# Latent attention in the order turn, score, turn, score, with the division in the turning product

### What is the reference?

```python
def mla_prompt_attn(q_nope, q_rope, ckv, k_rope, w_uk, w_uv):
    k_nope = jnp.einsum('nsc,chd->nshd', ckv, w_uk)
    v = jnp.einsum('nsc,chd->nshd', ckv, w_uv)
    ...
        s = (jnp.einsum('nqhd,nshd->nhqs', qn_b, k_nope)
             + jnp.einsum('nqhr,nsr->nhqs', qr_b, k_rope)).astype(jnp.float32) * MLA_SCALE
        qpos = i * Q_BLOCK + jnp.arange(Q_BLOCK)
        s = jnp.where(kpos[None, :] <= qpos[:, None], s, NEG)
        p = jax.nn.softmax(s, axis=-1).astype(v.dtype)
        return jnp.einsum('nhqs,nshd->nqhd', p, v)
```

### What was edited?

Per unit the orders become: TensorE turn, score, turn, score; ScalarE two copies out, then the two exponentials; VectorE first maximum, then the division of the unit before, then the second maximum. The probabilities stay undivided: `normalise` writes two diagonal matrices, the identity times the first chunk's factor and times the inverse sum, and the turn is a matrix product with such a diagonal in the place of a transpose. ScalarE's `scaled` is gone. A group ends with four turns beside its four keys, and `values` of the first pair stands at the head of unit 6. The first group's values are emptied by VectorE, which also copies the latent rows and sets the states up between them; the early scores come after the values; `early_turn`, `early_latent` and `early_back` move into the units 0, 1 and 3, and the making of the output weights into VectorE's first slot.

```diff
@@ normalise (VectorE)
-                    V.tensor_tensor(first[:, q], shift[:, q], inv[:, q], ALU.mult).then_inc(r_done, 1)
-                    V.tensor_scalar(prob[C % 4][:, 0:n], prob[C % 4][:, 0:n], inv[:, q], None, ALU.mult).then_inc(p1_done, 1)
+                    V.tensor_scalar(diag[U % 2][:, 0, :], ident[:, :], shift[:, q], inv[:, q], ALU.mult, ALU.mult).then_inc(p_done, 1)
+                    V.tensor_scalar(diag[U % 2][:, 1, :], ident[:, :], inv[:, q], None, ALU.mult).then_inc(p_done, 1)
@@ scaled (ScalarE)
-                def scaled(U):
-                    act.wait_ge(r_done, U + 1)
-                    nc.scalar.activation(prob[2 * U % 4], prob[2 * U % 4], ACT.Copy, scale=first[:, U % 4:U % 4 + 1]).then_inc(p0_done, 1)
@@ turned (TensorE)
-                    pe.wait_ge(p1_done if c else p0_done, U + 1)
+                    pe.wait_ge(p_done, C + 1)
                     if C:
                         pe.wait_ge(v_done, C)
                     for b in range(n // P):
-                        mm = nc.tensor.transpose(bank[:, 2, b * P:(b + 1) * P], prob[C % 4][:, b * P:(b + 1) * P], ident[:, :])
+                        mm = MM(bank[:, 2, b * P:(b + 1) * P], prob[C % 4][:, b * P:(b + 1) * P], diag[U % 2][:, c, :], start=True, stop=True)
@@ TensorE, ahead of the groups
+                values_of_keys(0, range(4))
+                latent_turn(1)
+                values_of_keys(0, range(4, KB))
                 early_scores()
-                values_of_keys(0)
-                latent_turn(1)
+                inputs(0, 0)
                 page_scores([0])
-                early_turn()
-                early_latent()
-                inputs(0, 0)
@@ TensorE, units
                     for u in range(2 * HG):
+                        if u == 6:
+                            values(2 * g)
+                        if u >= 2:
+                            turned(U + u - 2, 0)
                         scores(U + u, 0)
                         if u >= 2:
                             turned(U + u - 2, 1)
                         scores(U + u, 1)
-                        if u == 5:
-                            values(2 * g)
-                        if u:
-                            turned(U + u - 1, 0)
                         for f in extra[g].get(u, ()):
                             f()
-                    for i, (q, c) in enumerate(((6, 1), (7, 0), (7, 1))):
+                    for i, (q, c) in enumerate(((6, 0), (6, 1), (7, 0), (7, 1))):
                         if g + 1 < NG:
                             keys(g + 1, i)
                         turned(U + q, c)
-                    if g + 1 < NG:
-                        keys(g + 1, 3)
@@ ScalarE, units
-                latents_out(0)
                 early_exp()
-                values_of_keys(0)
-                latents_out(1)
-                early_turned()
...
+                        if u >= 2:
+                            turned_out(U + u - 2, 0)
+                            turned_out(U + u - 2, 1)
+                        exponential(U + u, 0)
                         for f in ahead[g].get(u, ()):
                             f()
-                        exponential(U + u, 0)
-                        if u >= 2:
-                            turned_out(U + u - 2, 1)
                         exponential(U + u, 1)
-                        if u:
-                            turned_out(U + u - 1, 0)
-                        scaled(U + u)
@@ VectorE, ahead of the groups and units
+                latents_out(0)
+                for kb in range(KB):
+                    first_values(kb)
+                    if kb == 3:
+                        latents_out(1)
+                    if kb < PB:
+                        block_state(kb)
                 early_max()
-                states_setup()
...
                         maximum(U + u, 0)
-                        for f in between[3 * u]:
-                            f()
+                        if u:
+                            normalise(U + u - 1)
                         maximum(U + u, 1)
-                        for f in between[3 * u + 1]:
-                            f()
-                        normalise(U + u)
-                        for f in between[3 * u + 2]:
-                            f()
+                        for fs in between[3 * u:3 * u + 3]:
+                            for f in fs:
+                                f()
+                    normalise(U + 7)
```

More of the change, by code:

```diff
@@ L1215, in build @@
             sem("sample_" + n) for n in ("transposed", "values_out", "latent", "latent_T", "tensor"))
-        s_done, m_done, e_done, r_done, p0_done, p1_done, t_done, v_done, pv_done, o_out = (
-            sem("attn_" + n) for n in ("scores", "max", "exp", "inverse", "probs_first", "probs_second", "turned", "turned_out", "values", "outputs"))
+        s_done, m_done, e_done, p_done, t_done, v_done, pv_done, o_out = (
+            sem("attn_" + n) for n in ("scores", "max", "exp", "diagonals", "turned", "turned_out", "values", "outputs"))
         few_q5, early_sums = sem("early_queries"), [sem("early_" + n) for n in ("tensor", "scalar", "vector")]
@@ L1223, in build @@
         t_q = q_tiles.take("A" * 12)
-        kv_tiles = Tiles(bank, 2, sem, "kv_tile", "A")
+        kv_tiles = Tiles(bank, 2, sem, "kv_tile", "AD")
         t_k, t_v = [0] * NG, [0] * NG
@@ L1227, in build @@
             t_k[g] = kv_tiles.take("A" * HG)
-            t_v[g] = kv_tiles.take("A" * KB)
+            t_v[g] = kv_tiles.take(("A" if g else "D") * KB)
         UNITS = ((0, 1, 2), (3, 4, 5), (6, 7), ())
@@ L1253, in build @@
             wuk, tri = sb("w_uk", [P, 2, H * NOPE // 2]), sb("mla_mask", [P, P + 4])
-            tri_r, ident_r = sb("mla_mask_r", [P, P], F32R), sb("ident_r", [P, P], F32R)
+            tri_r, ident_r = nc.alloc_sbuf_tensor_at("sb_mla_mask_r", [P, P], F32R, offset=at_wuk + 4 * H * NOPE), sb("ident_r", [P, P], F32R)
             mxs, nms, sums = sb("chunk_max", [P, 8]), sb("chunk_neg_max", [P, 8]), sb("chunk_sums", [P, 8])
-            shift, inv, first, total = (sb("unit_" + n, [P, 4]) for n in ("shift", "inverse", "first", "total"))
+            shift, inv, total = (sb("unit_" + n, [P, 4]) for n in ("shift", "inverse", "total"))
+            diag1 = sb("inverse_diagonals", [P, 2, P])
             e_mx, e_nm, e_sum, e_inv = sb("early_max", [64, 3]), sb("early_neg_max", [64, 1]), sb("early_sums", [64, 3]), sb("early_inverse", [64, 1])
@@ L1267, in build @@
             e_prob, e_probT, e_lat45, e_q = flat_b[0:64, 0:6 * P], flat_b[:, 6 * P:9 * P], flat_b[:, 9 * P:13 * P], flat_b[:, 13 * P:14 * P]
-            e_out, e_qr, e_corner = flat_b[0:64, 14 * P:16 * P], flat_b[NOPE:ROWS, 14 * P:14 * P + 64], sb("early_corner", [P, 64])
+            e_out, e_qr, e_corner = flat_b[0:64, 14 * P:16 * P], flat_b[NOPE:ROWS, 14 * P:14 * P + 64], diag1[:, 0, 0:64]
+            diag = (zq.rearrange("p m t -> p (m t)")[:, 512:512 + 2 * P].rearrange("p (c q) -> p c q", c=2), diag1)
             lat_rows = [spare[:, k * KVL:(k + 1) * KVL] for k in range(4)] + [e_lat45[:, k * KVL:(k + 1) * KVL] for k in range(2)]
@@ L1447, in sample_out @@
                     pe.wait_ge(olT_done, 1)
-                    pe.wait_ge(early_dve, 4)
+                    pe.wait_ge(early_dve, 5)
                     for h in range(H):
@@ L1459, in latent_turn @@
                     if part:
-                        pe.wait_ge(early_act, 1)
+                        pe.wait_ge(early_dve, 1)
                     for k in range(4) if part == 0 else (4, 5):
@@ L1478, in early_turn @@
                 def early_turn():
-                    pe.wait_ge(early_act, 3)
+                    pe.wait_ge(early_act, 1)
                     for k in range(6):
@@ L1484, in early_latent @@
                 def early_latent():
-                    pe.wait_ge(early_act, 4)
+                    pe.wait_ge(early_act, 2)
                     for k in range(6):
@@ L1490, in early_back @@
                 def early_back():
-                    pe.wait_ge(early_dve, 3)
+                    pe.wait_ge(early_dve, 4)
                     for c in range(2):
@@ L1499, in inputs @@
                             pe.wait_ge(s5in, 64)
+                            pe.wait_ge(early_dve, 2)
                         if v:
@@ L1524, in scores @@
                     if u == 0 and c == 0:
-                        pe.wait_ge(kv_tiles.empty["A"], kv_tiles.rank[t_v[g] + KB - 1] + 1)
+                        pe.wait_ge(kv_tiles.empty["A" if g else "D"], kv_tiles.rank[t_v[g] + KB - 1] + 1)
                     if C >= 2:
@@ L1538, in turned, with values_of_keys @@
                     for b in range(n // P):
-                        mm = nc.tensor.transpose(bank[:, 2, b * P:(b + 1) * P], prob[C % 4][:, b * P:(b + 1) * P], ident[:, :])
+                        mm = MM(bank[:, 2, b * P:(b + 1) * P], prob[C % 4][:, b * P:(b + 1) * P], diag[U % 2][:, c, :], start=True, stop=True)
```

(49 more changed lines are left out.)

### What does the profiler show before the change?

One profiled execution on the slowest core, in us unless ns is written; L12 is line 12 of the kernel. 1 busy time (PEld: TensorE's weight loads), 2 busy tenths in 40 slices (PEclk: granted clock), 3 DMA queues, 4 the chain that ended last, 5 costly groups with the idle time before them and its releaser, 6 DMA issues. The chain is left out here.

```text
span 949.9 us, 15423 instructions; the slowest of 8 cores (928.1 to 949.9 us)
## 1 busy us (share of the span) xinstructions
PE 847.2 (89%) x6161; PEld 698.5 (74%) x6161; DVE 533.3 (56%) x1184; ACT 424.3 (45%) x824; POOL 257.9 (27%) x180
## 2 busy tenths in 40 slices
PE   3999999778997797687867999999999999999995
PEld 3988876444564453344536999999999878999995
DVE  3544686468728758813361569999744265444401
ACT  4658137634534455346651465555443134322201
POOL 0268510055504100031011645555655100000000
PEclk9999997767786897899878899999999999999998
DMA  8554561022202200143205654444455599587660
GB/s 239 151 145 95 161 177 25 0 66 69 66 23 79 76 3 1 46 136 132 100 1 147 201 178 174 179 180 164 133 179 184 161 314 291 184 293 264 204 216 23
DMA packets 41520, 129.58 MB, mean 136 GB/s; under 512 B 7268, under 2 KB 21572, under 8 KB 34440
## 3 DMA queue, kind: packets, MB, share of 16 engines
q1 hardware_dynamic: 35560, 110.75, 37.3%
q0 software_dynamic: 5888, 17.83, 6.3%
HBM read 126.96 MB, written 1.09 MB: 135 GB/s over the span
## 5 line engine op out<-in xcount | busy, mean ns | idle before, releaser
L212 POOL TENSOR_TENSOR sb_trunk_weights_lo<-sb_stream_raw,sb_trunk_weights_hi 128x1024 fp32r<-128x1024 f32 (+2 forms) x46 | 115.5, 2512 | 113.9 <-ACT sb_trunk_weights_hi L196 57.0
L196 ACT CAST sb_trunk_weights_hi<-sb_stream_raw 128x2048 fp32r<-128x2048 f32 (+2 forms) x44 | 72.8, 1655 | 71.7 <-PE ps_bank L223 56.6
L357 POOL DMA_INDIRECT sb_stream_raw<-cache_T,sb_page_rows x64 | 68.8, 1074 | 128.5 <-PE ps_bank L1411 114.4
L223 PE MATMUL ps_bank<-sb_trunk_h_lo,sb_trunk_weights_hi 128*128 128x262 f32 x352 | 100.6, 286 | 0.0
L221 PE MATMUL ps_bank<-sb_trunk_h_hi,sb_trunk_weights_lo 128*128 128x262 f32 x352 | 100.4, 285 | 0.0
L222 PE MATMUL ps_bank<-sb_trunk_h_hi,sb_trunk_weights_hi 128*128 128x262 f32 x352 | 100.2, 285 | 0.0
L1931 DVE TENSOR_REDUCE sb_chunk_max<-ps_bank 128x1 f32<-128x512 f32 x64 | 42.0, 656 | 100.6 <-PE ps_bank L1528 97.3
L1528 PE MATMUL ps_bank<-sb_s_powers,sb_queries 97*128 97x512 f32 (+1 forms) x128 | 77.5, 703 | 0.5 <-ACT sb_u_tokens L1671 0.5
L212 DVE TENSOR_TENSOR sb_trunk_weights_lo<-sb_stream_raw,sb_trunk_weights_hi 128x1024 fp32r<-128x1024 f32 (+2 forms) x46 | 52.5, 1141 | 44.1 <-ACT sb_trunk_weights_hi L196 39.8
L1539 PEld LDWEIGHTS ps_bank<-sb_ident,sb_turn_area 128*128 128x128 f32 x176 | 22.8, 161 | 60.9 <-issue 58.4
L221 PEld LDWEIGHTS ps_bank<-sb_trunk_h_hi,sb_trunk_weights_lo 128*128 128x128 f32 x352 | 66.7, 189 | 0.1
(11 more groups left out here) (477 smaller groups left out, 2204.0 us busy)
## 6 DMA issues: line engine op xcount, KB each, us to landing
sb_stream_raw<-f_w_gu SPq DMA_DIRECT2D x28, 1024.0 KB, 4.9
sb_stream_more<-f_w_gu SPq DMA_DIRECT2D x16, 1024.0 KB, 5.6
sb_stream_raw<-f_w_down SPq DMA_DIRECT2D x22, 704.0 KB, 4.5
sb_stream_more<-f_w_down SPq DMA_DIRECT2D x10, 704.0 KB, 5.3
sb_stream_raw<-e_w_out SPq DMA_DIRECT2D x8, 768.0 KB, 6.3
sb_stream_raw<-o_w_in SPq DMA_DIRECT2D x6, 1024.0 KB, 7.9
sb_w_out_swa<-o_w_out SPq DMA_DIRECT2D x8, 512.0 KB, 12.5
sb_x_chunk<-x SPq DMA_DIRECT2D x6, 512.0 KB, 9.6
```

Source lines behind the costliest of these rows:

```text
L196: self.nc.scalar.copy(self.hi[:, n % self.RING, 0:width], self.stream.raw[:, n % SLOTS, 0:width]).then_inc(self.hi_done, 1)
L212: where.tensor_tensor(self.lo[n % self.RING][:, cols], self.stream.raw[:, n % SLOTS, cols], self.hi[:, n % self.RING, cols].bitcast(F32), ...
L223: return self.nc.tensor.matmul(out, hi, x_lo, start=False, stop=stop)
L357: nc.gpsimd.indirect_dma_start(out=ck[:, n % PR, :], out_offset=None, in_=A["cache_T"], in_offset=bass.IndirectOffsetOnAxis(ap=idx[:, n:n ...
```

### What were the times without the change?

| what | us |
|---|---|
| median of 3 executions | 946.21 (944.3 to 951.51) |
| the profiled execution | 951.69 |
| its span, slowest core (the cores: 928.1 to 949.9) | 949.9 |
| TensorE busy in the span | 847.2 |
| VectorE busy | 533.3 |
| ScalarE busy | 424.3 |

### What happened to the run time?

New time over old: 1.0187, so slower.

The changed kernel is slower: 963.6 us median of 4 executions (961.83 to 967.4) against 945.25 us (943.54 to 951.51) of the kernel before beside it, a ratio of 1.0187 with a 95% interval of 1.0131 to 1.0243. The profiled execution took 967.4 us; its cores span 942.3 to 965.6 us. In some executions the four cores of one die run at a lower granted clock and take longer, and the times and means of this document leave such dies out.

A forecast was written before the change was run, and what follows sets the result against it. Neither TensorE nor VectorE, each busy some 33 of 40 us, was the bound: they wait for each other through ScalarE. The 6.6 us wait and 10 of 18.3 us, less about 3, made 14 of 946: 932 us, range 921 to 947.

The forecast's parts named there:

- The turning product costs what the transpose did: TensorE's turns in the units: a product with a diagonal should cost the same, from four products 0.69 us, four turns 0.79.
- The strongest way to the other side: Units: half-pace products, 240 turns at 0.1 to 0.15 us more, and bunched VectorE slots; about 958 us; slower by over 1%: 0.14.
- The waits for ScalarE go and 10 us of them are gained: TensorE before its turns: of 18.3 us lost to ScalarE's copies out of bank 2, 10 us counted as gained.
- The wait at the first values goes: TensorE before the first group's values, which ScalarE couldn't empty while making the table: the 6.6 us wait goes.
- VectorE's own work hardly changes: VectorE in each unit: a 0.487 us division and a small operation go, two diagonals of about 0.24 us each come.
- the extra turns: One more turn at each group's end; with the output weights inside the first unit, gives back about 3 us.

### Why was the prediction wrong?

The prediction was 932 us, 14 us faster; the kernel became 18 us slower, outside the range. Two terms of its sum were put at nothing and were not: a new wait of TensorE for VectorE, and the doubled price of the turn. The main cause of the outcome is the first, where VectorE's state work stands. This work has three slots in a unit; the change put all three behind the second maximum, and TensorE's fixed order waits for one piece of the first slot, the reading of the real state product, before it may go on to the next unit's turns and scores. That wait was 2.3 to 2.8 us in the kernel before and 25 to 30 us in the changed one. With the first slots alone put back behind the first maximum, everything else as changed, the wait fell from 27.7 to 11.9 us (means over the cores) and attention ended 18.5 us earlier. That kernel took 945.1 and 951.4 us beside 950.4 us of the kernel before, and the mean over its cores was 937.9 us where the changed kernel's was 950.4 us. The same slots moved behind the second maximum in the old order alone cost a factor of 1.0123. Which of the two costs is the larger depends on the order: in the old one the products alone cost a factor of 1.017.

Point by point:

- **The turning product costs what the transpose did: wrong, and the second cause.** The step read four products against the identity in 0.69 us and four turns in 0.79 us. The count at the end of a timeline's row counts instructions, and those four were two products (the code makes two, one for each half of the latent), each issued as two. At a granted clock of 1.00, eight instructions for four blocks take 1.13 us in the changed kernel where four took 0.63 us before (medians over all cores). With the transposes alone put back, and the division left out by that, the mean core took 943.7 us, 6.7 less, and attention ended 10.6 us earlier. The Trainium skill, in Perfetto Trace Analysis, section Transposes, says that a logical transpose should be a transpose and not a standard matmul, since transposes have logic of their own that skips the arithmetic. The trace agrees with the advice, with two instructions a block against one; the reason given for it shows in no run here.
- **The strongest way to the other side was named rightly and weighed too lightly.** It held both causes, half the pace of the products and the pieces bunched behind the second maximum, and gave 958 us; the chance of being slower by over 1% was put at 0.14. Each was decidable: the instruction count from the code beside the row, and the wait from the two orders side by side, `inputs(v, 1)` on TensorE against `real_part(v)` on VectorE.
- **The waits for ScalarE go and 10 us of them are gained: the first half right, the second wrong.** TensorE's 13.1 and 5.2 us before its turns fell to about 2 us (on four of the cores 3.6 to 4.7 us stand there besides, without a releaser in the profile). The 10 us didn't come off the time, because the same engine now waited for VectorE, for which the sum had no term. Even with both costs undone, the mean core is 7.9 us under the kernel before (930.7 against 938.6) and the slowest core about 4 us (945.6 and 946.2 against 950.4), not 14.
- **The wait at the first values goes: right, but its gain and what gives it back were both mis-sized.** The first score came 13.4 us earlier, not 6.6. The wait itself was 6.6 us on two cores and 8.2 us on six; another 3.9 us (core 3, 199.5 to 203.4 us before) are the turn and the product of the early queries, which the change only moved from ahead of the first score into the first two units. The first group then took 12.7 us longer. With the output weights alone put ahead of the groups it took 5.4 us less; I had counted 3 us for them and the extra turns together. With the transposes and the first slots both put back it took 61.6 us against 53.7 before. The output weights and the early products, 5.4 and 3.9 us, are about as much as that, so it looks like moved work and not a cost of the new order; no kernel took the early products out again.
- **VectorE's own work hardly changes: right.** Two diagonals of 0.36 and 0.29 us stand for 0.487 and 0.159 us; the estimate of 0.24 us each was low. Its wait of 7.6 us for exponentials fell to 1.1 us.

A long wait also slows what comes after it. The stretches around the first one in the changed kernel, core 7 (start:end, length, busy of TensorE, its weight loads, VectorE, ScalarE and GpSimd, granted clock, DMA):

```profile
181.00:184.00 3.00, 2.64 (x27) 1.41 (x15) 1.77 (x7) 1.86 (x6) 1.90 (x2) 1.00 0.18 49
184.00:190.00 6.00, 0.00 (x0) 0.00 (x0) 5.79 (x13) 0.90 (x5) 2.26 (x2) 0.61 0.23 66
190.00:199.00 9.00, 8.37 (x38) 4.09 (x39) 5.38 (x15) 2.11 (x6) 3.78 (x4) 0.50 0.19 56
199.00:215.00 16.00, 11.72 (x103) 7.52 (x101) 13.46 (x34) 6.00 (x15) 8.48 (x8) 0.93 0.23 68
```

TensorE stood still for the six microseconds after 184, and in the nine after that it was granted 0.50, the 1.2 GHz level of its two; four score instructions took 3.78 us there and 1.77 us ahead of the wait. After its wait of 4.53 us at 210.7 the granted clock was 0.55 from 215.2 to 220. The Trainium skill, in TensorE: Matmul & The Clock Gate, section What's actually happening, says that the throttled state is the default and activity releases it. These rows agree: the clock fell while TensorE stood still, and in the stretch behind its return to work it was 0.93.

### What carries over to other kernels?

Where engines run fixed orders, moving work on one engine moves every wait that another has on it. So list, for each piece moved, who waits for it and what stands behind that wait in the waiter's order, before counting what the move saves. Count instructions against the loop that makes them: a float32 product here was two instructions a block and a transpose one, so folding a scaling into a transpose made TensorE's turn of four blocks 1.13 us long for 0.63, to save ScalarE, which was busy for 45% of the span and not the bound. A wait taken away is a gain only if the engine doesn't meet the next one at once; undoing each part alone and both together showed which part paid.

### What did the runs show of the hardware?

At a granted clock of 1.00 a turn of four blocks took 0.63 us as transposes and 1.13 us as products, at 0.50 it took 1.08 and 2.08 us (medians over the cores of the kernel before and the changed one). The doubled turns are 240 instructions more, or about 30 us for 240 blocks at 1.00 (an estimate from 0.63 and 1.13 us). What they added to TensorE's busy time, as a mean over the cores of the profiled executions, was 25.0 us in the order of before (863.7 with products, 838.7 with transposes), 22.9 us in the changed order (859.1 and 836.2) and 11.9 us in the changed order with VectorE's first slots behind the first maximum (850.1 and 838.2). The mean core took 16.9, 6.7 and 7.2 us more.

In the last two pairs the granted clock was higher with the products: 0.948 against 0.936, and 0.961 against 0.937. In the order of before it was not clearly so: 0.942 with products, against 0.934 in the profiled execution of the kernel before (two of its cores show 0.917 and 0.919, with 0.81 for a long stretch) and 0.939 in the ones beside the kernel with products. So it may be that a part of the added work was paid back by the clock in the changed order; no run sets that apart. Whether the products raise the clock by their kind or only by filling gaps, these runs don't tell.
